# Moving the weight split of every even attention step behind the step's elementwise chain

### What does this kernel compute?

```python
z = jnp.einsum('bhqd,bhkd->bhqk', qb, kb) * scale
log_keep = jnp.where(strict, jax.nn.log_sigmoid(-z), 0.0)
later = lax.cumsum(log_keep, axis=3, reverse=True) - log_keep
att = jnp.where(strict, jnp.exp(jax.nn.log_sigmoid(z) + later), 0.0)
outs.append(jnp.einsum('bhqk,bhkd->bhqd', att, vb))
...
return o @ w_o
```

### Which lines change?

In even steps ScalarE and VectorE did their halves of the split ahead of the elementwise chain; in odd steps behind it. Now both do it at the end of the step, in all 16 steps that have one. The same instructions are issued, in another order. TensorE, GpSimd and the loads have the program they had.

```diff
@@ ScalarE, attention(), step s: drop_both high part, att, [split], Abs/Exp/Ln, op_hi, [split]
                         act.activation(att[:, h % DEPTH], z_bank[h % DEPTH][:, 0:HW], ACT.Exp).then_inc(att_done, 1)
-                    if s < 16 and s % 2 == 0:
-                        split(step_chunk(st, s) + 2)
                     h = s
                     if h < NH:
                         act.wait_ge(z_done, h + 1)
...
-                    if s < 16 and s % 2:
+                    if s < 16:
                         split(step_chunk(st, s) + 2)
```

### What does the profiler show before the change?

How to read it: one execution, slowest core, us unless ns; L and a number is a source line. 1 busy time by engine, 2 the same in 40 slices (tenths; PEclk the granted TensorE clock), 3 DMA queues, 4 the chain that set the end, 5 groups by cost and what they waited for, 6 DMA issues and landing times.

```text
span 1113.8 us, 18771 instructions
## 1 busy us (share of the span) xinstructions
PE 1075.7 (97%) x7606; PEld 984.9 (88%) x7606; DVE 782.9 (70%) x893; ACT 588.9 (53%) x796; POOL 276.6 (25%) x285
## 2 busy tenths in 40 slices
PE   6899999969999999999999999999999999999997
PEld 6899999958999888888998888888998888888897
DVE  6688876877667777666687777666566677776676
ACT  6644436622236555554566565554577655555553
POOL 8799998970001100000220000001011200000021
PEclk9899999969999999999999999999999999999999
DMA  8465554522136556565555666556443455656552
GB/s 212 145 192 171 188 170 152 162 67 75 40 114 199 166 176 195 182 198 189 181 174 177 199 183 199 184 189 191 151 124 122 127 184 176 196 175 195 190 186 77
DMA packets 179675, 183.07 MB, mean 164 GB/s; under 512 B 16128, under 2 KB 173456, under 8 KB 179600
## 3 DMA queue, kind: packets, MB, share of 16 engines
q1 hardware_dynamic: 179456, 181.99, 52.4%
q10 hardware_dynamic: 144, 0.04, 0.0%
HBM read 180.95 MB, written 1.05 MB: 163 GB/s over the span
## 4 chain that ended last, share of the span: by engine, by line
PE 71%; DVE 4%; ACT 2%; issue 1%; POOL 0%; POOLq 0%; DVEq 0%; ACTq 0%
PE acc L1790 32%; PE acc L1792 16%; PE bank L1468 3%; PE bank L1469 2%; PE bank L1470 2%; PE acc L1468 2%; PE acc L1470 2%; PE acc L1469 2%; DVE w_lo L981 1%; PE acc L1600 1%; PE bank L1637 1%; PE stat L1624 1%; PE acc L1696 1%; PE misc L1600 0%; DVE op_both L994 0%
## 5 line engine op out<-in xcount | busy, mean ns | idle before, releaser
L981 DVE TENSOR_TENSOR w_lo<-raw,w_hi 128x1024 fp32r<-128x1024 f32 x346 | 453.9, 1322 | 200.3 <-ACT w_hi L643 198.4
L643 ACT ACTIVATE w_hi<-raw 128x1024 fp32r<-128x1024 f32 x346 | 356.4, 1039 | 231.4 <-PE acc L1792 88.4
L1790 PE MATMUL acc<-op_both,w_hi 128*128 128x512 f32 x1056 | 372.5, 397 | 1.2 <-DVE op_both L994 0.6
L1792 PE MATMUL acc<-op_both,w_lo 128*128 128x256 f32 x1056 | 296.2, 281 | 0.0
L1790 PEld LDWEIGHTS acc<-op_both,w_hi 128*128 128x128 f32 x1056 | 198.1, 188 | 49.5 <-issue 1.7
L1792 PEld LDWEIGHTS acc<-op_both,w_lo 128*128 128x128 f32 x1056 | 199.5, 189 | 0.0
L1468 PE MATMUL bank<-op_both,w_hi 128*128 128x256 f32 x576 | 170.5, 296 | 18.0 <-DVE op_both L994 13.1
L1790 PE MATMUL acc<-g_all,w_hi 128*128 128x512 f32 x528 | 183.2, 392 | 0.0
L1469 PE MATMUL bank<-op_both,w_lo 128*128 128x256 f32 x576 | 165.8, 288 | 0.0
L1470 PE MATMUL bank<-op_both,w_hi 128*128 128x256 f32 x576 | 165.8, 288 | 0.0
L468 POOL TENSOR_TENSOR square_sum<-squares 128x512 f32<-128x512 f32 x9 | 13.0, 1441 | 597.0 <-issue 596.0
(11 more groups left out here) (319 smaller groups left out, 1639.4 us busy)
## 6 DMA issues: line engine op xcount, KB each, us to landing
raw<-in_ffn_w_dram SPq DMA_DIRECT2D x258, 512.0 KB, 4.0
raw<-in_sb_w_qkv_dram SPq DMA_DIRECT2D x24, 512.0 KB, 4.1
raw<-in_s_w_glu_dram SPq DMA_DIRECT2D x16, 512.0 KB, 3.4
raw<-in_ple_gate_dram SPq DMA_DIRECT2D x16, 512.0 KB, 3.5
raw<-in_s_w_in_dram SPq DMA_DIRECT2D x8, 512.0 KB, 3.4
raw<-in_sb_w_o_dram SPq DMA_DIRECT2D x8, 512.0 KB, 3.6
raw<-in_ffn_w_dram SPq DMA_DIRECT2D x12, 256.0 KB, 3.2
raw<-in_ple_proj_dram SPq DMA_DIRECT2D x4, 512.0 KB, 3.5
```

The lines of the kernel that those rows point to most:

```text
L643: act.activation(w_hi[:, slot, 0:width], raw[:, slot, 0:width], ACT.Copy).then_inc(hi_done, 1)
L981: dve.tensor_tensor(w_lo[:, slot, 0:width], raw[:, slot, 0:width], w_hi[:, slot, 0:width].bitcast(F32), ALU.subtract).then_inc(lo_done, 1)
L1790: pe.matmul(pairs[h][:, m].rearrange("p i t -> p (i t)"), wh, x.rearrange("p i t -> p (i t)"), start=first, stop=False, skip_group_check=True)
L1792: return pe.matmul(pairs[h][:, m, 0, :], wl, x[:, 0, :], start=False, stop=last, skip_group_check=True)
```

### How long did it take before?

| | |
|---|---|
| time, median of 3 runs | 1115.56 us (1115.31 to 1116.8) |
| profiled execution | 1115.56 us, span 1113.8 us, granted clock 0.986 |
| TensorE busy | 1075.7 us, 97% |
| VectorE busy | 782.9 us, 70% |
| ScalarE busy | 588.9 us, 53% |
| split, ScalarE half (L643) | x346, mean 1039 ns |
| split, VectorE half (L981) | x346, mean 1322 ns |
| attention steps 0 to 18 | about 798 to 874 us of the span |

### What did the forecast say?

TensorE was taken to bound the attention steps; late w_lo stalls of 3.2 us (steps 4 to 10), 0.3 (step 2) and 1.1 (step 0) sum to 4.6 us on 1115.6, giving 1120.2 us, range 1118.4 to 1121.8.

### Faster or slower?

The edit cost 0.51% of the run time.

The kernel after takes 1121.69 us (median of 7 runs, 1120.13 to 1124.22). The kernel before took 1115.56 us in 7 runs beside it (1113.29 to 1117.74). The ratio is 1.0051, with a 95% interval of 1.0037 to 1.0064. By that ratio it is 5.7 us slower, within 4.1 to 7.1 us; the two medians differ by 6.1 us.

The account below looks back on a forecast made before the run.

Parts of the forecast that it names:

- What bounds the steps: Attention steps: TensorE bounds them, with no gap in the 18 us from 828; ScalarE and VectorE have spare time.
- Nothing gained at the front of the chain: Even steps: Abs starts 0.17 us after the split but is released by TensorE's scores, so moving the split gains nothing.
- Lead lost at TensorE's next chunk: Step 8: w_lo was ready 2.38 us before TensorE's chunk; moved, it ends at 838.3 and TensorE starts 0.8 us late.
- The terms of the sum: Attention stalls: 3.2 us for steps 4, 6, 8 and 10, 0.3 for step 2, 1.1 for step 0, together 4.6 us.
- Steps 4 to 10: Even steps 4, 6, 8 and 10: TensorE's chunk starts late by 0.8 us each, 3.2 us together.
- Step 0: First step: w_lo ready near 803.0, so TensorE starts near 803.1 instead of 802.01, a loss of 1.1 us.
- step 2: Even step without op_hi, the copy of the output tile: a loss of about 0.3 us.
- The delay repeats in each step: Even steps: TensorE's own scores release the next chain, so one delay does not shrink the next; 0.8 us each.
- Absorption in steps 12 and 14: Step 12's stall falls before scores that wait 1.37 us for att anyway and is absorbed; step 14 has lead enough.
- The way in which it wasn't slower: TensorE's waits behind step 13, ended by ScalarE, absorb the earlier stalls too; time stays 1115.6 us; within 0.2% had chance 0.09.

### Why was the prediction right, and where its terms were off?

Some words for what follows. An even step's `w_lo`, the low part of a weight chunk, is made by VectorE from ScalarE's `w_hi`, and TensorE needs it at the start of its chunk of the next even step. Abs, Exp and Ln are the start of a head's elementwise chain on ScalarE; "the stretch" is the time from the Abs of step 0 to that of step 14.

**What bounds the steps: right.** TensorE had no gap in 18 us of these steps before, and the kernel got slower once it had one in each pair of steps. The measured loss is 5.7 us (4.1 to 7.1), of which the trace shows 4.76 us in the stretch; 4.6 us was forecast. The time was forecast as 1120.2 us, 1118.4 to 1121.8, and the measured 1121.69 us lies just inside the upper end. The other 0.9 us of the loss isn't told apart from the spread of the runs.

**Nothing gained at the front of the chain: right.** The early split stood in ScalarE's wait for the scores. With the split gone, Abs waits 1.17 us in place of 0.17 for the same scores.

**Lead lost at TensorE's next chunk: right, and this is the main cause.** The loss is TensorE's wait for a `w_lo` that is ready only after TensorE wants it. Before, the `w_lo` of step 8 was ready 2.38 us ahead of its use. Moved behind Abs, Exp, Ln and the output tile, it comes 0.58 us after TensorE could have used it, and TensorE starts the chunk another 0.15 us later: 0.73 us. With TensorE multiplying by a resident tile in those chunks, so that it waits for none of these `w_lo`, and all else as in the change, the kernel took 1115.58 us (1.0001 of the kernel before, 0.9985 to 1.0017) and the stretch went from 66.56 back to 61.74 us.

**The terms of the sum.** Steps 4 to 10 were put at 0.8 us each and lost 0.73 to 0.76: ScalarE's split starts 0.26 us behind the start of the copy of the output tile, not 0.3 or more. Step 0 was put at 1.1 and lost 1.25, step 2 at 0.3 and lost 0.51. There `w_lo` took 1.30 and 1.29 us, not 1.23; it started while GpSimd's second select was at work. Step 2 was also put 0.5 us below the later steps because it has no such copy, and the copy holds the split up by 0.26 us only (the split starts 0.43 us behind Ln in step 2 and 0.69 us in step 8). The forecast of 4.6 us has errors of both signs that nearly cancel.

**The delay repeats in each step: right.** It was argued that a stall doesn't shrink the next one, because the next chain is released by TensorE's own late scores. The four stalls from step 4 to step 10 are equal to 0.03 us.

**Absorption in steps 12 and 14: right.** With only these two splits late the kernel took 1116.77 us (0.9994 of before). The stall of 0.55 us is in the trace, and the wait for att behind it is 0.62 us in place of 1.37. With only the six of steps 0 to 10 late it took 1121.65 us, and the stretch is 66.55 us: these are the whole loss. From the Abs of step 14 to the last low part of an output tile both kernels take 13.6 us, so the late split of step 14 cost nothing.

**The way in which it wasn't slower** had the later waits of TensorE, up to 1.5 us each, take up all stalls. They took up one. With only the six splits of steps 0 to 10 late these waits were as long as before, 1.4 us for att and 1.5 us for a later `w_lo`. The argument for it, that they end with work of ScalarE and VectorE which itself hangs on the late scores, agrees with that.

**What the same reasoning missed.** Applied to VectorE's half alone, it said 2.1 us; the stretch grew by 4.0 us and the kernel took 1120.72 us. It added up VectorE's durations and took GpSimd's select as 0.29 us, whatever VectorE does beside it. With `w_lo` starting right behind the low part of the output tile, 0.18 us after the first select, the second select took 1301 ns, and the chain through ScalarE became longer than TensorE's work. Letting VectorE wait for the selects first brought the spacing from 9.47 back to 8.93 us, where TensorE needed none of those `w_lo`. In the change itself ScalarE's half is late too, and `w_lo` waits for it: it starts 0.59 us after the first select in step 8 (838.92 against 838.33), and 0.31 us after it in step 0, and all selects take 0.29 us. That `w_lo` came late enough for the selects was luck of the forecast, which didn't look at it.

### What carries over to other kernels?

Before work on a helper engine is moved later, take from the trace when its result is ready and when the busiest engine starts to use it: what the shift exceeds the lead by, and the hand-over (0.15 us here), is the stall, and it comes back in every step if the helper's next start is released by the busiest engine. A gap in front of a wait on the bottleneck is a free place for such work; emptying it gains nothing. Then look at the next wait behind each stall, since a stall ahead of a longer wait costs nothing, and at what the moved instruction will now run beside.

### What did the runs show of the hardware?

- A GpSimd select of 128x128 floats took 294 ns alone and 1301 ns when VectorE's subtraction of two 128x1024 tiles in SBUF had started just ahead of it; it ended 0.15 us after that subtraction, which itself took its usual 1.22 us.
- A fraction of a microsecond decides which of the two waits. With the subtraction 0.17 to 0.18 us behind the start of the first of two selects, the two selects took 1.54 to 1.55 us and the subtraction 1.21 to 1.22; with the subtraction 0.15 to 0.16 us ahead of the first select, the two took 1.45 to 1.46. With 0.31 to 0.33 us the selects took 0.54 us and the subtraction 1.28 to 1.30. With 0.57 to 0.59 us both took their usual times, 0.54 and 1.22 to 1.23. Starts between 0.18 and 0.31 us were in no run.
- TensorE's granted clock was 0.84 on average over 10.44 us that followed 9.26 us in which it had been busy for 7.47 us, with a wait of 1.8 us near their end, and 1.00 again in the next interval. Of its two levels, 2.4 GHz is the 1.00 here, and from 811 to 813 us the clock was at 0.50, the 1.2 GHz; that cost 10.44 - 8.93 = 1.5 us. In the kernel after, the gaps of 0.55 us in 9.68 us left it at 1.00, and in the kernel with the same resident tile but without VectorE's wait for the selects, a wait of 1.55 us at the same place (ahead of the scores of step 2) was followed by 1.00 too. The fall is in one profile, and why it fell there wasn't tested.
